# Splitting all eight gate and up blocks of each expert in four pieces, with GpSimd making one half of the down matrix's low part

## The chip, the cores and the metric

The kernel runs on one core of a Trainium2 chip. The metric is device time in microseconds (us) of one execution. The engines are TensorE (PE, with its weight loads as PEld), VectorE (DVE), ScalarE (ACT), GpSimd (POOL) and SyncE (SP); sixteen DMA engines serve the core.

## What is computed

One decoder layer over 512 tokens of width 1024, float32 in and out: two attention branches, a gated merge, and a mixture of experts. The second half of the time goes to the experts, and the change lies there:

```python
scores = sigmoid(h @ w_router)                      # 64 experts, top 8 for each token
hg = einsum('td,edf->tef', xb, w_gate_e)            # per expert: 1024 -> 256
hu = einsum('td,edf->tef', xb, w_up_e)
hmid = silu(hg) * hu * gb[..., None]
routed = einsum('tef,efd->td', hmid, w_down_e)      # 256 -> 1024
out = x1 + routed + swiglu(h, w_gate_s, w_up_s, w_down_s)
```

A token goes to 8 of 64 experts, so an expert has 64 tokens on average; the kernel gathers up to 96 (`SLOTS`) and repeats for more only if an expert has more.

## The kernel before

**Precision by parts.** A float32 matmul takes TensorE two passes (two MATMUL records of one instruction in the trace). The kernel avoids this in most places: it rounds an operand to a high part (type fp32r, made by ScalarE with a Copy) and takes the rest as a low part (VectorE, raw less high), and multiplies high x high, high x low and low x high, three matmuls of one pass.

**Items.** The list of items is four shared-expert tiles (`SH` = 4) and then 64 experts. Weights of an expert are three DMAs of 1 MB from SP (`load_w`, line 459): gate and up into `wgu[slot]`, down into `wd[slot]`, four slots. Slot n is loaded for expert k when the gate and up of expert k-4 are done on TensorE (`gu_psum`), and its down matrix when the low parts of down of k-4 are made (`wd_ready`). SP issues gate, up and down in this order, for one expert after another.

**One expert on TensorE** (`step`, line 1705) is: gate and up of item `it` (`up_i`), turning the gathered rows of item it+1 (`transpose_rows`), the down step of item it-1 (`down_i`, two halves `h` of 512 columns, six matmuls each), turning the middle of `it` (`midT_i`), finding the slots of a later expert (`find_i`). Gate and up together are 8 blocks j of 128 rows, 512 columns wide. In `gate_up_split` (line 1633) the first four blocks (`PLAIN`) are plain float32 matmuls on `xT` and the raw weights, and the last four are split, in two pieces of two blocks (`gu_hi`, `gu_lo`; `xT_hi`, `xT_lo`), each piece 128 x 1024 elements. The pieces have a single buffer.

**ScalarE** (`step`, line 869) for item `it`: high part of piece 0 of the next expert (it waits for TensorE's piece 0 of this one, `gu_part`), `silu`, high part of piece 1 (waits `gu_psum`), high part of the rows `xT_hi`, two copies of y of item it-1 out of PSUM, the high part of the turned middle, and two high parts of the down matrix (`wd_i`, 128 x 1024 each).

**VectorE** (`expert`, line 1358) for expert k: low part of piece 0 of k+1 (line 1269), the product `mid`, low part of piece 1, `xT` and `xT_lo` (lines 1260, 1262), a copy of indices, the low part of the middle (1274), indices and gate (1237, 1238), one-hot (1233), and two low parts of the down matrix (`low_wd`, line 1279).

**GpSimd** (`pair`, line 586) for expert k: scatter of y of expert k into the output with an add (`scatter_k`: waits for both halves of y, for the kept indices and for the landing of the scatter before), then gather for expert k+5. Ahead of each of the two stands `take_turn` (line 553), a 16x1 addition of two SBUF operands that orders the two kinds of DMA.

## Time and profile before

| | |
|---|---|
| median of 3 runs | 1177.14 us (1176.3 to 1178.59) |
| profiled execution | 1175.43 us |
| its span, first to last instruction | 1173.3 us |
| granted TensorE clock, mean | 0.988 |
| busy: PE, PEld | 1141.6 us (97%), 782.6 us (67%) |
| busy: DVE, ACT, POOL | 736.6 (63%), 581.8 (50%), 280.6 us (24%) |
| HBM read, written | 271.40 MB, 29.42 MB |

The page divides the span in 40 slices of 29.3 us and gives each engine's busy share as a digit. A busy share is an average over stages; what a change is worth is read from the timeline of its stage. Matmuls are pipelined, so a matmul's duration is longer than the distance to the next, and costs are taken from distances between starts. The timeline gives, for each run of like instructions, its start, its duration and, in brackets, how long the engine stood idle ahead of it and who ended that. In it L1637 are the plain gate and up matmuls, L1643 the split ones, L1671 and L1650 turns of rows and middle, L1657 down; L808 and L859 are ScalarE's high parts, L1279 and L1269 VectorE's low parts.

### The profile page before, as it was taken

How to read it: one execution, taken by the hardware profiler on the slowest of the kernel's cores; microseconds unless marked ns; L12 is line 12 of the kernel's file. 1: busy time of each engine (PE TensorE's matmuls, PEld its weight loads, DVE VectorE, ACT ScalarE, POOL GpSimd, SP SyncE). 2: the span in 40 equal slices, each digit the busy share in tenths (PEclk: the TensorE clock that was granted, in tenths of full speed). 3: DMA queues.
4: the chain of work that ended last, by engine and by line, in shares of the span. 5: the costliest groups of instructions: out<-in, count | busy, mean ns of one | idle time of the engine just before them, and what ended most of it. 6: DMA issues, size and time to landing. Idle time of an engine off the chain costs nothing.

```text
span 1173.3 us, 17315 instructions
## 1 busy us (share of the span) xinstructions
PE 1141.6 (97%) x5426; PEld 782.6 (67%) x5426; DVE 736.6 (63%) x1317; ACT 581.8 (50%) x1026; POOL 280.6 (24%) x293
## 2 busy tenths in 40 slices
PE   8999999999999999999999999999999999999994
PEld 5889877877774584566666666666666666666662
DVE  6534476577754535476667667666776776677662
ACT  5434365444335211155555655555565555556552
POOL 0221012000000001133333334333333333333321
PEclk7999999999999999999999999999999999999997
DMA  6333222423230467379999999999999999999941
GB/s 202 106 109 108 73 73 64 152 61 99 76 144 19 156 247 287 115 285 368 356 357 359 356 361 351 361 360 350 362 360 360 355 363 359 354 356 359 358 138 26
DMA packets 65605, 284.63 MB, mean 243 GB/s; under 512 B 12515, under 2 KB 15083, under 8 KB 40604
## 3 DMA queue, kind: packets, MB, share of 16 engines
q1 hardware_dynamic: 51228, 250.50, 57.8%
q0 software_dynamic: 14336, 33.59, 12.2%
q8 instruction: 25, 0.41, 0.1%
q14 instruction: 16, 0.13, 0.0%
HBM read 271.40 MB, written 29.42 MB: 256 GB/s over the span
## 4 chain that ended last, share of the span: by engine, by line
PE 88%; DVE 5%; ACT 2%; DMA 1%; issue 1%; POOL 1%; SPq 0%; ACTq 0%; DVEq 0%
PE bank L1473 19%; PE bank L1637 19%; PE bank L1657 16%; PE bank L1643 15%; PE bank L1671 5%; PE bank L1422 2%; PE bank L1630 2%; PE bank L1616 2%; DVE w_lo L970 1%; PE bank L1612 1%; PE bank L1650 1%; ACT arena L730 1%; PE bank L1664 1%; DMA arena<-in_w_out 1%; PE bank L1527 1%
## 5 line engine op out<-in xcount | busy, mean ns | idle before, releaser
L1643 PE MATMUL bank<-gu_parts,xT_parts 128*96 128x512 f32 x768 | 213.9, 427 | 0.0
L556 POOL TENSOR_TENSOR turn<-minus_half 16x1 f32<-16x1 f32 x128 | 104.8, 819 | 439.3 <-DMA out<-arena,idxs 361.5
L1657 PE MATMUL bank<-w_lo 128*96 128x512 f32 (+1 forms) x816 | 204.9, 400 | 3.9 <-issue 3.0
L1643 PEld LDWEIGHTS bank<-gu_parts,xT_parts 128*96 128x96 f32 x768 | 124.0, 161 | 78.6 <-issue 34.1
L1657 PEld LDWEIGHTS bank<-w_lo 128*96 128x96 f32 (+1 forms) x816 | 130.7, 167 | 51.0 <-issue 3.6
L1473 PE MATMUL bank<-w_hi,hT_hi 128*128 128x512 f32 (+1 forms) x320 | 125.5, 392 | 2.9 <-DVE w_lo L970 1.5
L1269 DVE TENSOR_TENSOR gu_parts<-arena_x,gu_parts 128x1024 fp32r<-128x1024 f32 x64 | 78.3, 1223 | 70.0 <-ACT gu_parts L859 68.3
L1473 PE MATMUL bank<-w_hi,hT_lo 128*128 128x512 f32 (+1 forms) x320 | 122.2, 382 | 0.0
L1473 PE MATMUL bank<-w_lo,hT_hi 128*128 128x512 f32 (+1 forms) x320 | 122.2, 382 | 0.0
L1269 DVE TENSOR_TENSOR gu_parts<-arena,gu_parts 128x1024 fp32r<-128x1024 f32 x64 | 78.1, 1221 | 69.0 <-ACT gu_parts L859 69.0
L825 ACT ACTIVATE arena<-bank 96x512 f32<-96x512 f32 x128 | 76.1, 594 | 87.4 <-PE bank L1657 84.1
L1637 PE MATMUL bank<-arena 128*96 128x512 f32 x256 | 116.8, 599 | 0.0
L1637 PE MATMUL bank<-arena_x,arena 128*96 128x512 f32 x256 | 116.8, 599 | 0.0
L859 ACT ACTIVATE gu_parts<-arena_x 128x1024 fp32r<-128x1024 f32 x64 | 67.5, 1055 | 84.1 <-PE bank L1643 84.1
L859 ACT ACTIVATE gu_parts<-arena 128x1024 fp32r<-128x1024 f32 x64 | 67.4, 1055 | 82.8 <-PE bank L1643 80.1
L970 DVE TENSOR_TENSOR w_lo<-arena,w_hi 128x512 fp32r<-128x512 f32 (+1 forms) x112 | 69.1, 667 | 48.0 <-ACT w_hi L642 48.0
L566 POOL DMA_INDIRECT out<-arena,idxs x64 | 95.1, 1486 | 11.5 <-issue 9.5
L1279 DVE TENSOR_TENSOR w_lo<-arena,w_lo 128x1024 fp32r<-128x1024 f32 x66 | 77.6, 1215 | 1.4 <-ACT w_lo L808 1.4
L642 ACT ACTIVATE w_hi<-arena 128x512 fp32r<-128x512 f32 (+1 forms) x112 | 61.3, 605 | 32.1 <-PE bank L1473 20.5
L1279 DVE TENSOR_TENSOR w_lo<-arena_x,w_lo 128x1024 fp32r<-128x1024 f32 x64 | 75.2, 1215 | 1.2 <-ACT w_lo L808 1.2
L1637 PEld LDWEIGHTS bank<-arena_x,arena 128*96 128x96 f32 x256 | 39.4, 164 | 51.1 <-issue 51.1
L1473 PEld LDWEIGHTS bank<-w_hi,hT_hi 128*128 128x128 f32 x320 | 64.4, 201 | 13.5 <-issue 2.1
(189 smaller groups left out, 1792.2 us busy)
## 6 DMA issues: line engine op xcount, KB each, us to landing
arena<-in_w_gate_e SPq DMA_DIRECT2D x32, 1024.0 KB
arena<-in_w_up_e SPq DMA_DIRECT2D x32, 1024.0 KB
arena<-in_w_down_e SPq DMA_DIRECT2D x32, 1024.0 KB, 11.6
arena_x<-in_w_gate_e SPq DMA_DIRECT2D x32, 1024.0 KB
arena_x<-in_w_up_e SPq DMA_DIRECT2D x32, 1024.0 KB
arena_x<-in_w_down_e SPq DMA_DIRECT2D x32, 1024.0 KB, 9.3
arena<-in_w_in SPq DMA_DIRECT2D x14, 1024.0 KB, 5.4
arena<-in_w_gate SPq DMA_DIRECT2D x8, 1024.0 KB, 5.7
```

The lines of the kernel that those rows point to most:

```text
L556: nc.gpsimd.tensor_tensor(turn[:], minus_half[0:16, 0:1], minus_half[0:16, 0:1], ALU.add).then_inc(turns, 1)
L566: pool.indirect_dma_start(out=out_rows, out_offset=bass.IndirectOffsetOnAxis(idx[0:SLOTS, 0:1], 0), in_=y[slot][0:SLOTS, :], in_offset=Non ...
L642: nc.scalar.activation(split_of(w_hi, c, j), raw_of(c, j), ACT.Copy).then_inc(split_hi, 1)
L825: return nc.scalar.activation(y[n][0:SLOTS, h * 512:(h + 1) * 512], psY[h][0:SLOTS, :], ACT.Copy)
L859: nc.scalar.activation(gu_hi[:, :, 2 * c:2 * c + 2, :].rearrange("p g j c -> p g (j c)"), wgu[slot][:, :, j0:j0 + 2, :].rearrange("p g j c ...
L970: nc.vector.tensor_tensor(split_of(w_lo, c, j), raw_of(c, j), split_of(w_hi, c, j).bitcast(f32), ALU.subtract).then_inc(split_lo, 1)
L1269: nc.vector.tensor_tensor(flat(gu_lo, 2 * c), flat(wgu[slot], j0), flat(gu_hi, 2 * c).bitcast(f32), ALU.subtract).then_inc(gu_lo_ready, 1)
L1279: return nc.vector.tensor_tensor(wd_lo[:, :, cols], wd[slot][:, :, cols], wd_hi[:, :, cols].bitcast(f32), ALU.subtract)
L1473: last = nc.tensor.matmul(psD[n % 2][:, 0:chunk_cols(c)], left, right, start=(j == 0 and k == 0), stop=(j == ND - 1 and k == 2))
L1637: nc.tensor.matmul(out_, xT[n][:, j, :], wgu[slot][:, :, j, :], start=(j == 0), stop=False)
L1643: last = nc.tensor.matmul(out_, a[n][:, j, :], b[:, :, j, :], start=False, stop=(j == PLAIN - 1 and i == 2))
L1657: last = nc.tensor.matmul(psY[h][0:rows, :], midT[n][a][:, j, 0:rows], w[b][:, j, h * 512:(h + 1) * 512], start=(j == 0 and k == 0), stop= ...
```

## The change

`PLAIN` and `xT` go. All eight blocks are split, in `CHUNKS` = 4 pieces of two blocks (`PER`); high and low parts are eight pieces of 4 KB a partition, laid into free parts of the arena. Pieces 0 to 2 of the next expert may be rounded once TensorE has used the same piece of this one; piece 3 waits for all of gate and up. `xT_hi` and `xT_lo` are now for all blocks and have one buffer in place of two. SP loads gate and up of a slot when its low parts are made (`gu_lo_ready`). VectorE makes only the first half of the down matrix's low part; GpSimd makes the second (`second_low_wd`), behind the gather in `pair`, and TensorE's second down half waits for it (`wd_second`). The diff, without buffers, semaphores and the part before the first expert:

```diff
@@ sync @@
-                    for reg, v in zip(regs, (SH + k - 3, 2 * (k - 2))):
+                    for reg, v in zip(regs, (CHUNKS * (k - 3), k - 1, k - 3)):
...
-                    sp.wait_ge(gu_psum, read_gu)
+                    sp.wait_ge(gu_lo_ready, read_gu)
                     load_w(n, 0, k)
                     load_w(n, 1, k)
                     sp.wait_ge(wd_ready, read_d)
+                    sp.wait_ge(wd_second, read_second)
                     load_w(n, 2, k)
@@ gpsimd @@
+            def second_low_wd(k, slot):
+
+                pool.wait_ge(wd_hi_ready, 2 * k + 4)
+                nc.gpsimd.tensor_tensor(wd_lo[:, :, 512:1024], wd[slot][:, :, 512:1024], wd_hi[:, :, 512:1024].bitcast(f32),
+                                        ALU.subtract).then_inc(wd_second, 1)
+
             def pair(k, u):
                 scatter_k(k, u, 5 + 2 * k)
                 gather_k(k + 5, (u + 1) % 4, 6 + 2 * k)
+                second_low_wd(k + 1, (u + 1) % 4)
+
+            second_low_wd(0, 0)
...
             for k in range(E - 5, E):
                 scatter_k(k, k % 4, 5 + 2 * (E - 5) + k - (E - 5))
+                if k + 1 < E:
+                    second_low_wd(k + 1, (k + 1) % 4)
@@ scalar @@
-                if c == 0:
-                    after(act, gu_part, k)
-                    act.wait_ge(gu_psum, SH)
+                if c < CHUNKS - 1:
+                    after(act, gu_part, (CHUNKS - 1) * (k - 1) + c + 1)
                 else:
                     act.wait_ge(gu_psum, SH + k)
...
+            def xT_hi_k(k):
                 act.wait_ge(xT_psum, k + 1)
...
+                act.wait_ge(gu_psum, SH + k)
...
+                for c in range(2):
+                    nc.scalar.activation(xT_hi[:, c * HALF:(c + 1) * HALF, :], turned_rows(c), ACT.Copy).then_inc(xT_hi_ready, 1)
 
             def step(it, n, slot, more=True):
                 k = it - SH
                 if more:
-                    gu_hi_k(k + 1, (slot + 1) % 4, 0)
+                    for c in range(CHUNKS - 1):
+                        gu_hi_k(k + 1, (slot + 1) % 4, c)
                 silu_i(it, n, SLOTS)
                 if more:
-                    gu_hi_k(k + 1, (slot + 1) % 4, 1)
-                    xT_hi_k(k + 1, 1 - n)
+                    xT_hi_k(k + 1)
+                    gu_hi_k(k + 1, (slot + 1) % 4, CHUNKS - 1)
@@ vector @@
             def expert(k, u, ix=True, oh=True, xt=True):
 
                 if xt:
-                    gu_lo_k(k + 1, (u + 1) % 4, 0)
+                    for c in range(CHUNKS - 1):
+                        gu_lo_k(k + 1, (u + 1) % 4, c)
                 dve.wait_ge(idx_ready, k + 1)
                 mid_i(SH + k, u % 2, SLOTS, gate[0:SLOTS, u:u + 1])
                 if xt:
-                    gu_lo_k(k + 1, (u + 1) % 4, 1)
-                    xT_k(k + 1, (u + 1) % 2)
+                    xT_k(k + 1)
+                    gu_lo_k(k + 1, (u + 1) % 4, CHUNKS - 1)
...
-                for h in range(2):
-                    dve.wait_ge(wd_hi_ready, 2 * k + 3 + h)
-                    low_wd(u, h).then_inc(wd_ready, 1)
+                dve.wait_ge(wd_hi_ready, 2 * k + 3)
+                low_wd(u, 0).then_inc(wd_ready, 1)
@@ tensor @@
-                for j in range(PLAIN):
-                    nc.tensor.matmul(out_, xT[n][:, j, :], wgu[slot][:, :, j, :], start=(j == 0), stop=False)
-                pe.wait_ge(xT_split, k + 1)
-                for c in range(2):
-                    pe.wait_ge(gu_lo_ready, 2 * k + c + 1)
-                    for j in range(2 * c, 2 * c + 2):
+                for c in range(CHUNKS):
+                    pe.wait_ge(gu_lo_ready, CHUNKS * k + c + 1)
+                    for j in range(PER):
+                        if j == 0 and c % 2 == 0:
+                            pe.wait_ge(xT_split, 2 * k + c // 2 + 1)
                         for i, (a, b) in enumerate(((xT_hi, gu_hi), (xT_hi, gu_lo), (xT_lo, gu_hi))):
...
-                    pe.wait_ge(wd_ready, 1 + h if is_shared(it) else 2 * (it - SH) + 3 + h)
+                    if is_shared(it):
+                        pe.wait_ge(wd_ready, 1 + h)
+                    elif h == 0:
+                        pe.wait_ge(wd_ready, it - SH + 3)
+                    else:
+                        pe.wait_ge(wd_second, it - SH + 1)
```

## Rows read from the trace of the kernel before

**Rows 1.** The page, first lines and slices: busy time, then tenths in 40 slices.
```profile
PE 1141.6 (97%) x5426; PEld 782.6 (67%) x5426; DVE 736.6 (63%) x1317; ACT 581.8 (50%) x1026; POOL 280.6 (24%) x293
...
DMA  6333222423230467379999999999999999999941
```

**Rows 2.** Timeline of one expert: start, duration (us), engine, line, operation, count, idle before.
```profile
640.82 3.65 PE L1637 MATMUL bank<-arena_x,arena 128*96 128x512 f32 x8
...
641.36 2.00 ACT L808 ACTIVATE w_lo<-arena_x 128x1024 fp32r<-128x1024 f32 x2
...
642.09 0.55 DVE L1233 TENSOR_TENSOR arena_x<-iota_b,arena 128x384 bf16<-128x384 bf16 x1
...
642.56 2.35 DVE L1279 TENSOR_TENSOR w_lo<-arena_x,w_lo 128x1024 fp32r<-128x1024 f32 x2
...
643.91 3.33 PE L1643 MATMUL bank<-gu_parts,xT_parts 128*96 128x512 f32 x12
...
647.08 1.02 PE L1671 MATMUL bank<-cst,arena 96*128 96x96 f32 x8
647.12 1.23 DVE L1269 TENSOR_TENSOR gu_parts<-arena,gu_parts 128x1024 fp32r<-128x1024 f32 x1 [2.21 <-ACT gu_parts L859]
647.28 0.38 ACT L818 ACTIVATE arena_x<-bank 96x256 f32<-96x256 f32 x1 [0.19 <-PE bank L1643]
...
647.89 2.99 PE L1657 MATMUL bank<-w_lo 128*96 128x512 f32 x12
648.26 0.47 DVE L1246 SCALAR_TENSOR_TENSOR arena_x<-arena_x,gate,bank 96x256 f32<-96x256 f32 x1
648.51 0.48 ACT L867 ACTIVATE xT_parts<-bank 128x384 fp32r<-128x384 f32 x1
...
650.25 0.55 DVE L1262 TENSOR_TENSOR xT_parts<-bank,xT_parts 128x384 fp32r<-128x384 f32 x1
...
650.71 0.36 PE L1650 MATMUL bank<-cst,arena_x 96*128 96x96 f32 x2
...
650.91 0.59 ACT L825 ACTIVATE arena<-bank 96x512 f32<-96x512 f32 x1 [0.79 <-PE bank L1657]
...
651.08 3.65 PE L1637 MATMUL bank<-arena 128*96 128x512 f32 x8
```

**Rows 3.** Timeline, GpSimd and VectorE: three steps at 643 to 654, and at 519.
```profile
643.70 1.26 POOL L556 TENSOR_TENSOR turn<-minus_half 16x1 f32<-16x1 f32 x1 [6.09 <-DMA out<-arena,idxs]
...
645.12 1.45 POOL L566 DMA_INDIRECT out<-arena,idxs  x1 [0.16 <-issue]
...
646.87 1.00 POOL L560 DMA_INDIRECT arena<-hn_dram,idxg  x1 [0.24 <-issue]
...
653.79 1.43 POOL L556 TENSOR_TENSOR turn<-minus_half 16x1 f32<-16x1 f32 x1 [5.92 <-DMA out<-arena,idxs]
...
519.43 2.35 DVE L1279 TENSOR_TENSOR w_lo<-arena_x,w_lo 128x1024 fp32r<-128x1024 f32 x2
```

**Rows 4.** Timeline, GpSimd: a scatter at 519 and a turn at 1143.
```profile
519.10 4.04 POOL L566 DMA_INDIRECT out<-arena,idxs  x1 [0.57 <-DVE gate L1238]
...
1143.73 0.18 POOL L556 TENSOR_TENSOR turn<-minus_half 16x1 f32<-16x1 f32 x1 [8.27 <-ACT arena L825]
```

**Rows 5.** DMA over 540 to 1110, and landing times in 540 to 580, 1040 to 1080.
```profile
DMA packets 36388, 203.90 MB, mean 358 GB/s; under 512 B 7925, under 2 KB 7925, under 8 KB 15083
...
q1 hardware_dynamic: 23965, 174.50, 81.0%
...
arena<-in_w_down_e SPq DMA_DIRECT2D x2, 1024.0 KB, 7.9
...
arena<-in_w_down_e SPq DMA_DIRECT2D x2, 1024.0 KB, 12.8
```

**Rows 6.** Groups of GpSimd instructions by shape: busy us, mean ns, idle before.
```profile
L549 POOL MEMSET arena<- 128x1024 f32 x4 | 3.6, 952 | 6.1 <-PE bank L1422 6.1
```

**Rows 7.** Windows 1115 to 1125: engines' busy us, granted clock, DMA share, GB/s.
```profile
1115.00:1120.00 5.00, 5.00 (x25) 3.33 (x24) 2.68 (x3) 2.13 (x4) 2.88 (x4) 1.00 1.01 356
1120.00:1125.00 5.00, 5.00 (x21) 2.98 (x20) 3.52 (x8) 3.67 (x7) 0.00 (x0) 1.00 0.83 271
```

**Rows 8.** Timeline of the end: the last expert's gate and up is over here.
```profile
1149.28 2.93 PE L1657 MATMUL bank<-w_lo 128*96 128x512 f32 x12
```

More of the change, by code:

```diff
@@ L181, in layer @@
         with ExitStack() as view_ctx:
-            below, xT_parts, between, gu_parts = (view_ctx.enter_context(nc.sbuf_tensor(name, [P, kb * KB], dt)) for name, kb, dt in (
-                ("below", 32, f32), ("xT_parts", 8, mybir.dt.float32r), ("between", 56, f32), ("gu_parts", 16, mybir.dt.float32r)))
+            _, gu_more, _, xT_parts, _, gu_parts = (view_ctx.enter_context(nc.sbuf_tensor(name, [P, kb * KB], dt)) for name, kb, dt in (
+                ("below", 16, f32), ("gu_more", 4, mybir.dt.float32r), ("beside", 12, f32), ("xT_parts", 8, mybir.dt.float32r),
+                ("between", 48, f32), ("gu_parts", 28, mybir.dt.float32r)))
         arena = sb("arena", [P, 121 * KB])
@@ L498, in _ @@
                 store_base(t)
-            regs = [sp.alloc_register(f"turn_value{i}") for i in range(2)]
+            regs = [sp.alloc_register(f"turn_value{i}") for i in range(3)]
             with sp.Fori(1, E // 4) as m:
@@ L888, in _ @@
                 if it == SH - 1:
[L889 removed]
+                    xT_hi_k(0)
+                    gu_hi_k(0, 0, CHUNKS - 1)
                 midT_i(it, it % 2, P)
[L891 to L893 removed]
+                if it == SH - 2:
+                    act.wait_ge(hn_ready, NT)
+                    act.wait_ge(onehot_ready, 1)
+                    act.wait_ge(logits_psum, 1)
+                    for c in range(CHUNKS - 1):
+                        gu_hi_k(0, 0, c)
+            for c in range(CHUNKS - 1):
+                gu_hi_k(1, 1, c)
             silu_i(SH, 0, SLOTS)
[L895 to L896 removed]
+            xT_hi_k(1)
+            gu_hi_k(1, 1, CHUNKS - 1)
             midT_i(SH, 0, SLOTS)
@@ L1254, in idx_k, with xT_k @@
                 read_idx(slot, idx_ready)
-            def xT_k(k, n):
+            def xT_k(k):
                 dve.wait_ge(xT_psum, k + 1)
-                after(dve, gu_psum, SH + k - 1)
-                turned = [psT[c][:].rearrange("p (j s) -> p j s", j=PLAIN)[:, :, 0:SLOTS] for c in range(2)]
-                nc.vector.tensor_copy(xT[n], turned[0]).then_inc(xT_ready, 1)
-                dve.wait_ge(xT_hi_ready, k + 1)
-                nc.vector.tensor_tensor(xT_lo[n], turned[1], xT_hi[n].bitcast(f32), ALU.subtract).then_inc(xT_split, 1)
+                dve.wait_ge(gu_psum, SH + k)
+                for c in range(2):
+                    dve.wait_ge(xT_hi_ready, 2 * k + c + 1)
+                    half = slice(c * HALF, (c + 1) * HALF)
+                    nc.vector.tensor_tensor(xT_lo[:, half, :], turned_rows(c), xT_hi[:, half, :].bitcast(f32), ALU.subtract).then_inc(xT_split, 1)
             def gu_lo_k(k, slot, c):
-                dve.wait_ge(gu_hi_ready, 2 * k + c + 1)
-                j0 = PLAIN + 2 * c
-                flat = lambda t, j: t[:, :, j:j + 2, :].rearrange("p g j c -> p g (j c)")
-                nc.vector.tensor_tensor(flat(gu_lo, 2 * c), flat(wgu[slot], j0), flat(gu_hi, 2 * c).bitcast(f32), ALU.subtract).then_inc(gu_lo_ready, 1)
+                dve.wait_ge(gu_hi_ready, CHUNKS * k + c + 1)
+                flat = lambda t: t.rearrange("p g j c -> p g (j c)")
+                raw_part = wgu[slot][:, :, PER * c:PER * (c + 1), :]
+                nc.vector.tensor_tensor(flat(gu_lo[c]), flat(raw_part), flat(gu_hi[c]).bitcast(f32), ALU.subtract).then_inc(gu_lo_ready, 1)
             def low_midT(n, rows_):
@@ L1349, in _ @@
             mid_i(3, 1, P, 1.0)
-            xT_k(0, 0)
+            xT_k(0)
+            for c in range(CHUNKS - 1):
+                gu_lo_k(0, 0, c)
             y_shared(2)
             low_midT_i(3, 1, P)
-            for c in range(2):
-                gu_lo_k(0, 0, c)
+            dve.wait_ge(y_ready, 6)
+            gu_lo_k(0, 0, CHUNKS - 1)
             idx_k(3, 3)
@@ L1360, in expert @@
                 if xt:
-                    gu_lo_k(k + 1, (u + 1) % 4, 0)
+                    for c in range(CHUNKS - 1):
+                        gu_lo_k(k + 1, (u + 1) % 4, c)
                 dve.wait_ge(idx_ready, k + 1)
@@ L1682, in up_i @@
                 else:
-                    for k in range(2):
-                        pe.wait_ge(w_in_sem[slot][k], lands(it - SH, 16, slot))
-                    pe.wait_ge(xT_ready, it - SH + 1)
-                    gate_up_split(it - SH, n, slot).then_inc(gu_psum, 1)
+                    gate_up_split(it - SH, n).then_inc(gu_psum, 1)
             def down_i(it, n):
```

50 lines of the change are left out of this document (22 added, 28 removed).

## The prediction

> **What bounds the kernel now.** I began with the page. TensorE is busy for 97% of the span [rows 1], and in the second half, where the 64 experts run, the DMA engines are full in every slice as well [rows 1]. So there are two candidates, and the timeline of one expert has to separate them. In it [rows 2] the first gate-and-up matmul of an expert stands at 640.82 and that of the next at 651.08: a period of 10.26 us, 64 of them, without a hole on TensorE. I write all places below as microseconds after the 640.82 of the expert, k being the expert whose down step runs in that stretch. TensorE's 10.26 us are: gate and up from 0 to 6.26 (647.08 less 640.82), turning the next rows to 7.07, twelve down matmuls to 9.89 (650.71), the turned middle, the slot search and the next start at 10.26 [rows 2].
>
> The DMA side, third: over 540 to 1110 us the weight queue moved 174.50 MB in 570 us [rows 5], 0.306 MB/us, and one expert is 3.146 MB (three loads of 1 MB): 10.28 us per expert. The time from issue to landing of a down matrix grows from 7.9 us early to 12.8 us late [rows 5], so the queue always has a backlog and slowly falls behind TensorE. The kernel has two bounds 0.02 us apart. TensorE sets the end only because four slots of weights let it run ahead of the queue's delay.
>
> The fourth view is GpSimd's timeline, since it gets new work. Its small add `turn` takes 0.18 us at 1143.73 [rows 4] but 1.26 us at 643.70, until 644.96, and 1.43 us at 653.79, until 655.22 [rows 3]; VectorE's pair of 128x1024 subtractions (two SBUF inputs each) runs 642.56 to 644.91 [rows 2]. `turn` arrives during the first of the pair, is not let in between the two, and ends 0.05 us behind the second. The descriptor step of a scatter does the same: it starts at 519.10 and takes 4.04 us in place of 1.45, beside VectorE's pair of 519.43 to 521.78 [rows 3, 4]. So a GpSimd instruction that reads SBUF is kept out while VectorE runs subtractions back to back. The Trainium skill ("SBUF — State Buffer", Who interferes with whom) says that a VectorE instruction with two SBUF inputs and a GpSimd instruction that reads SBUF exclude each other whole; by that rule, the trace agrees.
>
> **The change, part by part.** (1) TensorE. The four plain blocks (8 instructions, two passes each block) go and 12 split matmuls come. Down matmuls of the same width take 2.82 us for twelve (647.89 to 650.71), 0.235 each; the split ones of gate and up measured from the second on are a little closer, 0.23 [rows 2]. So 24 x 0.23 = 5.53 us in place of 6.26: 0.73 us less, and TensorE's own period becomes 9.53 us. Its second down half, which starts after six down matmuls, at 7.07 + 1.44 = 8.51 now, would start at 7.78.
>
> (2) ScalarE gets two more 128x1024 roundings (1.05 each, 0.95 in a train, as two take 2.00) and one more of the rows (0.48) [rows 2]: about 2.5 us on some 6.1, so 8.6 of 9.53. It fits. Its order matters: the two down roundings stand at 0.54 to 2.54 [rows 2], and the first three pieces of the next gate and up follow at once, since TensorE has left their pieces by then (1.4, 2.8 and 4.2). The first piece is rounded at 2.44 to 3.49, the others 0.95 later each.
>
> (3) VectorE gets two more subtractions of gate and up and loses one of down: its sum rises by one of 1.22. The order again: its remaining down subtraction stands at 1.74 to 2.95 (642.56 and one half of the pair), behind a one-hot with two SBUF inputs at 1.27 [rows 2]. Then the three pieces of gate and up run from 3.53 (0.04 behind ScalarE, as 647.12 behind 647.08) in a train of 1.13 + 1.13 + 1.22 = 3.48 us, because ScalarE delivers every 0.95 us and VectorE needs 1.13: the train ends at 7.01 without a gap. By itself VectorE still fits: about 8.4 us of work.
>
> (4) GpSimd gets the 128x1024 subtraction of the second down half, and TensorE waits for it. In GpSimd's order stand ahead of it the turn and the scatter of the expert before, then the turn and the gather. The scatter's condition, y, is complete at 0.42 (650.91 + 0.59 less 651.08 [rows 2]); turn 0.18, and the scatter's descriptors run 0.84 to 2.3. The second turn reads SBUF and meets the one-hot and the down subtraction until 2.95; it ends at 3.0. The gather starts 0.24 later and takes 1.0 [rows 3]: 3.24 to 4.24. Its read passes ahead of the train (it starts 0.29 before it, today 646.87 against 647.12, 0.25, and takes 1.00). The new subtraction stands ready at 4.25, which is 0.7 us behind the train's start. It waits to 7.05.
>
> Its duration T no row shows. The nearest is GpSimd's memset of the same 128x1024, 0.952 us [rows 6], one pass that only writes: the lower bound is 0.95. Two reads and a write one after another give 2.86. I take two passes and the 0.18 of the smallest turn: 2.1 us, an estimate that one read passes beside the write and the other does not, which is also near the middle of the two bounds. The Trainium skill ("GPSIMD Engine Reference", Elementwise — side-by-side cycle accounting) has 4497 ns for 2048 elements, half of which is 2.25 us as an estimate; it would add 0.15 us a period, 9 us in all.
>
> So the second half is ready at 7.05 + 2.1 = 9.15, with the wait's reaction 9.23; TensorE wanted it at 7.78 and stands for 1.45 us. Behind this wait in its queue stand the turned middle, the slot search and the whole next gate and up, so all of it is paid: 9.53 + 1.45 = 10.98 us per expert, 0.72 more than today. ScalarE's y and down roundings move with TensorE, so next time everything stands at the same places and the miss repeats. The fourth gate-and-up subtraction, shut out until 9.15, is wanted a period later: free.
>
> (5) Moved waits. SP now loads gate and up when the low parts are made, a few us earlier, and a down matrix about 5 us later (behind GpSimd); the slots hold more than two experts' lead (20 us) against a landing of 13: nothing. The scatter behind the scatter before: landing takes about 9 us against 10.98: nothing. The four plain-block waits that go were never last (TensorE has no hole [rows 2]). The extra work of ScalarE and VectorE before expert 0: within 1 us either way.
>
> **The sum.** 59 experts run with a gather behind the scatter: 59 x 0.72 = 42.5. The last four have no gather, the subtraction is ready at 2.3 and gets in before the train every other time: 0. First gate and up: -0.7. Last expert, GpSimd in place of VectorE for the second half: +1. Span 1173.3 + 42.8 = 1216.1; the profiled execution lies 2.1 us above its span (1175.43), so 1218.2; the median of the runs lies 1.7 above it (1177.14): **1220 us**.
>
> **The rivals.** *The transfers bound, and the kernel gets faster.* If GpSimd's subtraction is short (T under about 1.4: 7.05 + 1.4 + 0.08 is 0.75 behind 7.78, and 9.53 + 0.75 = 10.28), or gets in between two pieces, the compute period comes under 10.28 and the queue sets the end. It can't go below this: the DMA engines run full to about 1124 (their share is 1.01 in 1115 to 1120 and 0.83 in 1120 to 1125 [rows 7]), the new kernel starts them perhaps 1 us earlier and moves two or three more scatters before that point, so up's last MB lands at about 1122.5. Then three roundings and subtractions (to +4.8), the middle 0.47, the first half of the rows 0.55, 24 matmuls 5.53: gate and up of the last expert end 11.4 later, at 1134; today they end at 1149.3 [rows 8] and the span 24.0 later. 1134 + 24 + 1 = 1159, with 3.8: 1163 us. TensorE alone would give 63 x 0.73 = 46 us, 1131; 30 us of that would be lost to the queue. For it speaks that the miss is only 0.7 us; against it that each term of GpSimd's sequence is a row. The Trainium skill ("SBUF — State Buffer", A bandwidth-pool intuition that's wrong) puts what HBM gives one core at about 358 GB/s. The trace moves 358 over the 570 us [rows 5], and agrees; by that rule too the 10.28 us stand, whatever the engines do.
>
> *VectorE becomes the bound.* If GpSimd is let in behind the first piece, at 4.66, VectorE's train waits 2.1 us, and its work of 8.4 and the 2.1 follow one another: 10.5 us. 59 x 0.24 = 14: about 1192. Against it: in the pair of today the second subtraction always goes first, with 0.3 us between its input and its turn, as here.
>
> *Later still.* If the gather's read misses the train by those hundredths, gather and subtraction both follow it: ready at 10.3, a stall of 2.5, period 12.05: 59 x 1.8 = 106, about 1283.
>
> **How the numbers follow.** The forecast has 0.6, with its own range from T = 1.7 (0.4 x 59 = 24 less, 1196) to T = 2.86 (0.76 x 59 = 45 more, 1265). The transfer-bound case has 0.2 (1155 to 1170), VectorE as the bound 0.1, later still 0.06, and 0.04 for a balance that ends where it is today. The range of 8 in 10 goes from 1158 to 1262: it leaves out the last rival, the top of T and the lowest part of the transfer-bound case. This kernel's measurement can tell 0.2%, 2.4 us, from no change. Faster 0.2, same 0.04, slower 0.76.
>
> **What would show it.** Right: the start of one expert's gate and up to the next is 11.0 us (for T = 2.1); GpSimd's subtraction starts or ends (its record may span the wait, as `turn`'s does) 2 us behind the third VectorE piece; TensorE has a hole of 1.4 us ahead of its second down half, ended by GpSimd; the DMA engines are no longer full (358 x 10.28 / 10.98 = 335 GB/s in all) and landing times stay flat. Wrong: no such hole, a DMA share of full to the end, a period that sits at 9.5 first and at 10.3 once the lead is eaten. Part (1) is right if the second gate-and-up matmul to the last takes 23 x 0.23 us. The step most likely to fail is the 0.7 us miss of the train, then T.

## The result, and the profile after

The changed kernel takes **1239.26 us** (median of 4 runs, 1238.49 to 1250.84) against 1177.28 us for the kernel before on the same chip: a ratio of 1.0549, 95% interval 1.0486 to 1.0611. It is slower by about 62 us. The prediction was 1220 us, with a range of 1158 to 1262, and "slower" at 0.76.

The page of the changed kernel, beside [rows 1] (busy us, share of the span, count; then the chain that ended last):

```profile
span 1236.5 us, 18740 instructions
...
PE 1120.2 (91%) x5682; PEld 820.5 (66%) x5682; DVE 860.3 (70%) x1381; ACT 727.9 (59%) x1218; POOL 539.5 (44%) x357
...
DMA  6234122314220854688999889989899989988951
...
POOL 25%; issue 14%; PE 10%; ACT 2%; POOLq 1%; DMA 1%; DVE 1%; ACTq 0%; DVEq 0%
```

TensorE has fallen from 97% to 91% and no other engine is above 70%. Nothing is full, so a wait sets the time. The chain names GpSimd. The waits of the stretch 600 to 700 us give its size (us in total, times, longest):

```profile
ACT arena L843 <- PE bank L1684: 18.6, 9, 2.1
...
PE bank L1684 <- POOL w_lo L596: 12.1, 9, 1.4
...
DVE gu_parts L1294 <- ACT gu_parts L875: 6.9, 18, 0.6
```

L596 is GpSimd's new subtraction and L1684 the down matmuls: 1.35 us in each expert. The first line is ScalarE waiting for y because TensorE is late. It is an effect and not a cause.

The timeline of one expert of the changed kernel, beside [rows 2]. Its first gate-and-up matmul stands at 659.72, that of the next expert at 670.93. L1669 is gate and up, L1294 VectorE's pieces of gate and up, L1304 its half of down, L563 `turn`, L573 the scatter, L567 the gather.

```profile
659.72 1.62 PE L1669 MATMUL bank<-gu_parts,xT_parts 128*96 128x512 f32 x6
...
660.46 0.18 POOL L563 TENSOR_TENSOR turn<-minus_half 16x1 f32<-16x1 f32 x1 [2.71 <-ACT arena L843]
...
661.00 0.55 DVE L1258 TENSOR_TENSOR arena_x<-iota_b,arena 128x384 bf16<-128x384 bf16 x1
...
661.19 2.82 POOL L573 DMA_INDIRECT out<-arena,idxs  x1 [0.55 <-DVE gate L1263]
...
661.46 1.21 DVE L1304 TENSOR_TENSOR w_lo<-arena_x,w_lo 128x1024 fp32r<-128x1024 f32 x1
...
663.24 1.23 DVE L1294 TENSOR_TENSOR gu_parts<-arena,gu_parts 128x1024 fp32r<-128x1024 f32 x1 [0.56 <-ACT gu_parts L875]
663.56 0.95 POOL L563 TENSOR_TENSOR turn<-minus_half 16x1 f32<-16x1 f32 x1
...
664.38 1.22 DVE L1294 TENSOR_TENSOR gu_parts<-arena,gu_more 128x1024 fp32r<-128x1024 f32 x1
664.66 1.81 POOL L567 DMA_INDIRECT arena<-hn_dram,idxg  x1
...
665.35 1.02 PE L1698 MATMUL bank<-cst,arena 96*128 96x96 f32 x8
665.51 1.22 DVE L1294 TENSOR_TENSOR gu_parts<-arena,gu_parts 128x1024 fp32r<-128x1024 f32 x1
...
666.16 1.60 PE L1684 MATMUL bank<-w_lo 128*96 128x512 f32 x6
...
666.50 2.47 POOL L596 TENSOR_TENSOR w_lo<-arena_x,w_lo 128x1024 fp32r<-128x1024 f32 x1
...
667.04 1.01 DVE L1287 TENSOR_TENSOR xT_parts<-bank,xT_parts 128x384 fp32r<-128x384 f32 x2
...
669.10 1.62 PE L1684 MATMUL bank<-w_lo 128*96 128x512 f32 x6 [1.35 <-POOL w_lo L596]
...
670.93 0.68 PE L1669 MATMUL bank<-gu_parts,xT_parts 128*96 128x512 f32 x2
```

Read it down GpSimd's column, in us after 659.72. The turn takes 0.18. The scatter's step starts at 1.47 and takes 2.82 in place of the 1.45 of [rows 3]: it is kept out while VectorE runs the one-hot and its half of down, until 2.95. The second turn takes 0.95, until the end of piece 0. The gather takes 1.81 in place of 1.00, because piece 1 keeps it out until 5.88. The subtraction stands at 6.78 and is done at 9.25. TensorE would have started its second half at 7.87 (where it stands in experiment 7, with nothing in its way); it starts at 9.38, and the next expert 1.83 later: a **period of 11.21 us**.

**The account.** Between the first expert's start and the last one's lie 705.93 us (499.63 to 1205.56), against 645.94 before (497.12 to 1143.06). Of these 60.0 us, 54 periods of 11.21 in place of 10.26 make 51.1 (605.2 against 554.1); the first six (10.25, 12.55, 11.71, 12.60, 11.30, 11.99) make 8.8; the last three make 0.1. The first expert starts 2.5 us later and the part behind the last start is 0.7 longer. Sum 63.2, and the spans are 1236.5 and 1173.3. In the third of the six, behind holes of TensorE, the granted clock fell to the lower of its two levels (1.2 in place of 2.4 GHz) for 3.4 us (mean 0.57 from 523 to 527, 1.00 before and behind), which can be at most 1.7 of the 8.8; from 600 to 1100 us it is 1.00 in both kernels.

The transfers, over 540 to 1110 us as in [rows 5]:

```profile
DMA packets 33168, 185.35 MB, mean 325 GB/s; under 512 B 7258, under 2 KB 7258, under 8 KB 13840
...
q1 hardware_dynamic: 21740, 158.31, 72.5%
...
arena<-in_w_down_e SPq DMA_DIRECT2D x26, 1024.0 KB, 4.8
```

The DMA engines are no longer full (325 GB/s against 358), and a down matrix lands 4.8 us after its issue, where late in the kernel before it took 12.8.

### The profile page after: what moved, and what is told of

The parts are those of the page before. It is cut to its first block, busy times and chain, and to the rows that moved or that the text cites. A ratio compares the mean times of both kernels' runs of the same rounds, so it can differ in the third digit from the quotient of the medians.

```text
span 1236.5 us, 18740 instructions
## 1 busy us (share of the span) xinstructions
PE 1120.2 (91%) x5682; PEld 820.5 (66%) x5682; DVE 860.3 (70%) x1381; ACT 727.9 (59%) x1218; POOL 539.5 (44%) x357
## 3 DMA queue, kind: packets, MB, share of 16 engines
q0 software_dynamic: 14336, 33.59, 10.9%
## 4 chain that ended last, share of the span: by engine, by line
POOL 25%; issue 14%; PE 10%; ACT 2%; POOLq 1%; DMA 1%; DVE 1%; ACTq 0%; DVEq 0%
POOL w_lo L596 11%; PE bank L1684 8%; POOL arena L567 8%; POOL turn L563 5%; ACT arena L843 2%; PE bank L1669 2%; POOL out L573 1%; DMA out<-arena,idxs 1%; ACT w_lo L840 0%; DVE gate L1263 0%; POOLq L329 0%; PE bank L1698 0%; DVE gu_parts L1294 0%; POOLq L608 0%; DVE idxg L1262 0%
## 5 line engine op out<-in xcount | busy, mean ns | idle before, releaser
L1669 PE MATMUL bank<-gu_parts,xT_parts 128*96 128x512 f32 x1280 | 343.3, 398 | 0.6 <-DVE gu_parts L1294 0.4
L1684 PE MATMUL bank<-w_lo 128*96 128x512 f32 (+1 forms) x816 | 219.5, 407 | 81.7 <-POOL w_lo L596 77.8
L1669 PEld LDWEIGHTS bank<-gu_parts,xT_parts 128*96 128x96 f32 x1280 | 202.2, 162 | 83.0 <-issue 0.9
L1684 PEld LDWEIGHTS bank<-w_lo 128*96 128x96 f32 (+1 forms) x816 | 126.6, 167 | 147.3 <-ACT arena L843 97.4
L573 POOL DMA_INDIRECT out<-arena,idxs x64 | 171.3, 2677 | 31.5 <-issue 22.4
L563 POOL TENSOR_TENSOR turn<-minus_half 16x1 f32<-16x1 f32 x128 | 86.4, 675 | 223.1 <-ACT arena L843 170.5
L1294 DVE TENSOR_TENSOR gu_parts<-arena_x,gu_parts 128x1024 fp32r<-128x1024 f32 x96 | 142.8, 1487 | 23.2 <-ACT gu_parts L875 23.2
L1294 DVE TENSOR_TENSOR gu_parts<-arena,gu_parts 128x1024 fp32r<-128x1024 f32 x96 | 137.3, 1430 | 22.0 <-ACT gu_parts L875 21.9
L567 POOL DMA_INDIRECT arena<-hn_dram,idxg x64 | 108.9, 1702 | 9.6 <-issue 1.1
L875 ACT ACTIVATE gu_parts<-arena_x 128x1024 fp32r<-128x1024 f32 x96 | 101.5, 1058 | 5.5 <-DMA out<-arena 3.1
L875 ACT ACTIVATE gu_parts<-arena 128x1024 fp32r<-128x1024 f32 x96 | 101.5, 1058 | 0.7 <-PE bank L1669 0.6
L1669 PE MATMUL bank<-gu_more,xT_parts 128*96 128x512 f32 x256 | 91.3, 397 | 0.0
L596 POOL TENSOR_TENSOR w_lo<-arena,w_lo 128x1024 fp32r<-128x1024 f32 x32 | 79.2, 2476 | 2.1 <-ACT w_lo L826 1.3
```

Source lines behind the costliest of these rows:

```text
L563: nc.gpsimd.tensor_tensor(turn[:], minus_half[0:16, 0:1], minus_half[0:16, 0:1], ALU.add).then_inc(turns, 1)
L567: pool.indirect_dma_start(out=xg[slot][0:SLOTS, :], out_offset=None, in_=hn_dram, in_offset=bass.IndirectOffsetOnAxis(idxg[slot][0:SLOTS, ...
L573: pool.indirect_dma_start(out=out_rows, out_offset=bass.IndirectOffsetOnAxis(idx[0:SLOTS, 0:1], 0), in_=y[slot][0:SLOTS, :], in_offset=Non ...
L596: nc.gpsimd.tensor_tensor(wd_lo[:, :, 512:1024], wd[slot][:, :, 512:1024], wd_hi[:, :, 512:1024].bitcast(f32), ALU.subtract).then_inc(wd_s ...
L875: nc.scalar.activation(gu_hi[c].rearrange("p g j c -> p g (j c)"), wgu[slot][:, :, PER * c:PER * (c + 1), :].rearrange("p g j c -> p g (j ...
L1294: nc.vector.tensor_tensor(flat(gu_lo[c]), flat(raw_part), flat(gu_hi[c]).bitcast(f32), ALU.subtract).then_inc(gu_lo_ready, 1)
```

## The experiments

Ten kernels were run. The theory to be tested: TensorE waits for GpSimd's subtraction in each expert; it is late because VectorE's subtractions keep GpSimd out, and because it is long itself. The rivals: the transfers, VectorE's own load, and TensorE's new instructions.

**1. VectorE makes both halves again.** The changed kernel with GpSimd's subtraction taken out of `pair` (its calls ahead of the first expert and behind the last scatters go as well).

```diff
                 low_wd(u, 0).then_inc(wd_ready, 1)
+                dve.wait_ge(wd_hi_ready, 2 * k + 4)
+                low_wd(u, 1).then_inc(wd_second, 1)
@@ gpsimd @@
-                second_low_wd(k + 1, (u + 1) % 4)
```

> The changed kernel, but VectorE makes both low parts of the down matrix; GpSimd only scatters and gathers. My theory (the cost is TensorE's wait for GpSimd, whose subtraction stands behind scatter, gather and VectorE's train): VectorE's own chain is 3.5 (three pieces) + 0.45 + 1.0 + 1.2 + 0.1 + 1.1 + 2.35 = 9.7 us, below the 10.28 of the transfers, so the transfers set the end: 1160 to 1175 us. Rival A (the four blocks more overload ScalarE and VectorE by themselves): a period above 10.6, 1200 us or more.

Measured: 1160.05 us (1158.72 to 1171.92), ratio 0.9894 (0.9837 to 0.9951). This kernel is faster than the one before by 1.1% (0.5 to 1.6%). All of the loss, and more, comes with the move of the subtraction to GpSimd. Its experts stand 9.62 us apart from the third to the twenty-eighth; after that the periods are uneven, 9.6 to 11.4, because loads come late. Its DMA slices on the page and the waits of 1000 to 1100 us:

```profile
DMA  5343221412422185459999999999999999999962
...
ACT gu_parts L870 <- DMA arena<-in_w_up_e: 8.6, 6, 1.8
...
ACT gu_parts L870 <- DMA arena_x<-in_w_up_e: 5.1, 3, 2.1
```

**2. Only GpSimd's part of the change.** The kernel before, with the second half of the low part of down moved to GpSimd behind the gather.

```diff
-                for h in range(2):
-                    dve.wait_ge(wd_hi_ready, 2 * k + 3 + h)
-                    low_wd(u, h).then_inc(wd_ready, 1)
+                dve.wait_ge(wd_hi_ready, 2 * k + 3)
+                low_wd(u, 0).then_inc(wd_ready, 1)
@@ gpsimd: pair @@
                 gather_k(k + 5, (u + 1) % 4, 6 + 2 * k)
+                second_low_wd(k + 1, (u + 1) % 4)
```

> The kernel before, with nothing but the second low part of the down matrix moved to GpSimd, behind the gather. Theory: no train of three subtractions stands ahead of it (VectorE's next piece comes at 6.3), it runs from about 4.3 to 6.5, TensorE wants it at 8.5: within 0.3% of 1177. Rival B (GpSimd's subtraction is too slow or too late wherever it stands): a hole ahead of TensorE's second down half and 1190 us or more.

Measured: 1203.95 us (1202.5 to 1205.65), ratio 1.024 (1.0218 to 1.0262). I had expected no change, and this missed. The periods go back and forth between 10.26 and 11.25 us. From the longer kind (timeline; L591 is GpSimd's subtraction, L1282 VectorE's piece of gate and up, L1649 plain gate and up, L1273 a copy of the turned rows that they need):

```profile
693.92 2.40 POOL L591 TENSOR_TENSOR w_lo<-arena_x,w_lo 128x1024 fp32r<-128x1024 f32 x1
...
694.60 2.81 DVE L1282 TENSOR_TENSOR gu_parts<-arena,gu_parts 128x1024 fp32r<-128x1024 f32 x1 [3.34 <-ACT gu_parts L872]
...
699.55 3.65 PE L1649 MATMUL bank<-arena 128*96 128x512 f32 x8 [0.85 <-DVE arena L1273]
```

GpSimd comes first here and holds VectorE out: the piece takes 2.81 us in place of 1.23, and what stands behind it on VectorE is late for TensorE. TensorE's waits name GpSimd nowhere; they name this copy, 23.0 us in 28 times, of the 27.3 us by which the span is longer (1200.6 against 1173.3). So the subtraction costs time in a second way, through VectorE. I had looked for it only as a wait of TensorE. The line of L591 also gives the duration that no row of before had: VectorE stood idle for 3.34 us until 694.60, and where nothing was in its way the subtraction took **2.40 us** (2.42 in the next period).

**3. The subtraction ahead of the gather.**

```diff
                 scatter_k(k, u, 5 + 2 * k)
+                second_low_wd(k + 1, (u + 1) % 4)
                 gather_k(k + 5, (u + 1) % 4, 6 + 2 * k)
-                second_low_wd(k + 1, (u + 1) % 4)
```

> The changed kernel with GpSimd's order scatter, subtraction, gather. If VectorE's train shuts GpSimd out as a whole, as the prediction had it, the subtraction still starts at 7.0 and nothing changes: 1235 to 1242. If GpSimd gets in behind the piece that runs when it asks (as the turn and the gather do in the changed kernel's trace), it runs from about 4.8 to 7.0, TensorE no longer waits for it, but two of VectorE's pieces stand 2.2 us: VectorE's chain is the bound at 10.6 to 10.8, 1203 to 1215 us.

Measured: 1232.37 us (1226.27 to 1238.45), ratio 1.0494 (1.046 to 1.0528). This lies outside both expected ranges. Periods are irregular, 9.6 to 13.7. Two neighbours in its timeline show why: in the first, VectorE's train runs on and keeps the subtraction out, in the second the subtraction gets in and keeps VectorE's piece out.

```profile
697.11 7.04 POOL L596 TENSOR_TENSOR w_lo<-arena_x,w_lo 128x1024 fp32r<-128x1024 f32 x1
...
704.28 1.64 PE L1684 MATMUL bank<-w_lo 128*96 128x512 f32 x6 [1.16 <-POOL w_lo L596]
...
709.64 4.28 DVE L1294 TENSOR_TENSOR gu_parts<-arena,gu_parts 128x1024 fp32r<-128x1024 f32 x1 [0.56 <-ACT gu_parts L875]
709.95 2.87 POOL L596 TENSOR_TENSOR w_lo<-arena_x,w_lo 128x1024 fp32r<-128x1024 f32 x1
```

TensorE's clock stood at its lower level eight times for 3.4 us between 600 and 1200 us (the mean of the whole span is 0.974, against 0.988 before), so a part of this loss, at most some 14 us, is the clock.

**4. The subtraction ahead of scatter and gather.** `second_low_wd` is the first line of `pair`, and of the last four scatters.

> The changed kernel with GpSimd's order subtraction, scatter, gather. The subtraction starts as soon as VectorE's down piece is over (3.0) and shuts out VectorE's train until 5.2. Theory: TensorE's wait for GpSimd goes altogether and VectorE's chain with 2.2 us of standing in it is the bound, 10.6 to 10.9: 1200 to 1220 us. Rival C (the scatter, now 2.2 us later, holds up y and with it TensorE): a wait of ScalarE's y copies for the scatter, and 1239 or more.

Measured: 1219.86 us (1218.49 to 1220.85), ratio 1.0367 (1.0345 to 1.0389), the upper end of the expectation. Periods of 10.90 and 11.04 take turns, with the same two pictures: a piece of VectorE takes 3.85 us beside a subtraction of 2.41, then a subtraction takes 6.68 beside the train, and TensorE waits for it 1.18 us. TensorE's wait was expected to go altogether; it stays in every other expert. Earlier in GpSimd's queue is better by 19 us than behind the gather, and still 43 us slower than before.

**5. Half the subtraction.** GpSimd subtracts 128x512 in place of 128x1024; the other half of its part is left out.

```diff
-                nc.gpsimd.tensor_tensor(wd_lo[:, :, 512:1024], wd[slot][:, :, 512:1024], wd_hi[:, :, 512:1024]...
+                nc.gpsimd.tensor_tensor(wd_lo[:, 0, 512:1024], wd[slot][:, 0, 512:1024], wd_hi[:, 0, 512:1024]...
```

> The changed kernel, but GpSimd subtracts only one of the two 512-column rows of the second half (128x512 in place of 128x1024); the other keeps an old low part, which leaves out a part of the computation. The full one takes 2.2 us behind the lock. Theory (place plus duration make TensorE's wait): ready 1.1 us sooner, the wait falls from 1.35 to 0.3, a period of about 9.9 until the lead over the transfers is eaten, then theirs: 1160 to 1175 us. Rival A' (the periods are long because VectorE's and GpSimd's instructions shut each other out, wherever they end): more than half of the 62 us stays, 1205 or more.

Measured: 1175.3 us (1173.16 to 1177.67), ratio 0.999 (0.9979 to 1.0001), 0.3 us above the expected range. The loss is gone, and the steady period is 10.13 us. Its timeline (this expert starts at 697.74, the next at 707.86):

```profile
702.68 1.80 POOL L567 DMA_INDIRECT arena<-hn_dram,idxg  x1 [0.16 <-issue]
...
704.51 1.40 POOL L596 TENSOR_TENSOR w_lo<-arena_x,w_lo 128x512 fp32r<-128x512 f32 x1
...
706.04 1.62 PE L1684 MATMUL bank<-w_lo 128*96 128x512 f32 x6 [0.26 <-POOL w_lo L596]
...
707.86 1.38 PE L1669 MATMUL bank<-gu_parts,xT_parts 128*96 128x512 f32 x5
```

The subtraction starts at 6.77, as in the changed kernel, and is 1.07 shorter; the period is 1.08 shorter. So between 1.40 and 2.47 us what this instruction takes is paid in full in the period. The start is the same although the scatter stands at 3.18 here and not at 1.47 (its turn waits for the landing of the scatter before): piece 0 keeps the second turn out until 4.78, the gather comes at 4.94 as before, and piece 1 keeps it out.

**6. TensorE doesn't wait for GpSimd.** The second down half takes the low part of the first half, so what it computes is another thing; GpSimd makes its part all the same, and ScalarE waits for it behind its second copy of y.

```diff
-                        pe.wait_ge(wd_second, it - SH + 1)
+                        pe.wait_ge(wd_hi_ready, 2 * (it - SH) + 4)
...
-                        last = nc.tensor.matmul(psY[h][0:rows, :], midT[n][a][:, j, 0:rows], w[b][:, j, h * 512:(h + 1) * 512],
+                        half = h * (1 - b) if rows == SLOTS else h
+                        last = nc.tensor.matmul(psY[h][0:rows, :], midT[n][a][:, j, 0:rows], w[b][:, j, half * 512:(half + 1) * 512],
@@ scalar @@
+                    if h == 1:
+                        after(act, wd_second, it - SH)
```

> The changed kernel; GpSimd still makes the second low part, at the same place and with all 1024 elements, but TensorE's second down half multiplies with the first half's low part instead, so that nothing waits for GpSimd's (a changed computation); ScalarE's next rounding of the second half waits for GpSimd's read. Theory (TensorE's wait is the cost): period 9.6 to 10.0, then the transfers': 1160 to 1170 us. Rival D (GpSimd shutting out VectorE is what costs): VectorE's fourth piece still stands and the period stays above 10.6, 1205 or more.

Measured: 1202.27 us (1198.17 to 1209.82), ratio 1.0228 (1.0183 to 1.0273), between the two expectations. Of the 62 us, 37 go with TensorE's wait, and some 25 stay. Most periods are 9.6 to 10.9, with five of 14.3 to 15.2. In its timeline (L1296 is the piece, L826 ScalarE's rounding of down, L1679 the turned middle):

```profile
649.08 1.06 ACT L826 ACTIVATE w_lo<-arena_x 128x1024 fp32r<-128x1024 f32 x1 [4.83 <-POOL w_lo L596]
...
657.22 0.60 PE L1679 MATMUL bank<-cst,arena_x 96*128 96x96 f32 x2 [4.53 <-DVE arena_x L1273]
...
709.23 2.40 POOL L596 TENSOR_TENSOR w_lo<-arena_x,w_lo 128x1024 fp32r<-128x1024 f32 x1
709.25 3.47 DVE L1296 TENSOR_TENSOR gu_parts<-arena,gu_parts 128x1024 fp32r<-128x1024 f32 x1
```

The windows view of 655 to 660 us (the granted clock is the last number but two):

```profile
655.00:660.00 5.00, 2.78 (x11) 2.14 (x12) 5.00 (x10) 3.06 (x5) 1.73 (x3) 0.61 1.05 361
```

3.47 us for a piece of 1.21: GpSimd holds VectorE here too. But the 25 us aren't its price. The five long periods and the one behind each make 132.7 us together; the other 53 have a mean of 10.19, less than the 10.26 of the kernel before. Each of the five begins with the wait that this experiment added: ScalarE stands 3.7 to 4.8 us for the subtraction, TensorE then stands 4.0 to 4.5 us, and the clock falls to its lower level for 3.4 or 6.8 us (0.61 above, 1.00 before). These ten periods cost 30.7 us over the mean of the others. What GpSimd still costs in the other 53, beside the 9.61 that TensorE takes by itself (experiment 7), is 0.58 each; how much of this is VectorE being held and how much ScalarE's new wait (13.9 us in eight times from 700 to 800 us) isn't settled.

**7 and 8. Small loads.** Experiment 1, and the kernel before, each with 16 columns of one of the two rows of 1024 in the loads of down from expert 4 on; the rest of those matrices isn't loaded and the old content is used.

```diff
-                    load_w(n, 2, k)
+                    sp.dma_start(wd[n][:, 0, 0:16], w_down_e[bass.ds(k, 1)].rearrange(...)[:, 0, 0:16]).then_inc(w_in_sem[n][2], 16)
```

> As e1 (VectorE makes both low parts), but from expert 4 on the down load brings 16 columns of 1024 x 2 in place of 1 MB, so later experts multiply with old down matrices (a part of the data is left out). Theory (in e1 the period is 9.6 for 27 experts and then the transfers' 10.2): 9.62 to the end, some 36 x 0.55 = 20 us less than e1, 1138 to 1144 us. If e1's later periods had another cause (VectorE at 93 to 97%), 1155 to 1160.

> The kernel before with the same small down loads from expert 4 on. Theory (TensorE alone sets its 10.26, the transfers are 0.02 beside it): no change, 1176 within 0.3%. If the transfers already held it up, faster by more than 5 us.

Measured: 1137.64 us (1136.69 to 1139.62), ratio 0.9674 (0.9658 to 0.969), for the first, and 1176.24 us (1174.82 to 1177.78), ratio 0.9994 (0.9984 to 1.0003), for the second. The second came as expected, the first 0.4 us below its range. The kernel before doesn't gain when a third of its weights stays away, so TensorE alone sets its 10.26 us. The kernel of experiment 1 gains 22 us, and its period is 9.61 from the third expert to the last four:

```profile
692.89 1.61 PE L1666 MATMUL bank<-gu_parts,xT_parts 128*96 128x512 f32 x6
...
702.50 1.61 PE L1666 MATMUL bank<-gu_parts,xT_parts 128*96 128x512 f32 x6
```

That is TensorE's own period after the change.

**9. A train of two.** The first seven kernels left open why the subtraction starts at 6.8. The prediction said: it waits for the end of VectorE's train of three pieces. The timeline above says: it is the gather's end. Here VectorE makes piece 2 behind the product and the rows.

```diff
-                    for c in range(CHUNKS - 1):
+                    for c in range(2):
                         gu_lo_k(k + 1, (u + 1) % 4, c)
...
                     xT_k(k + 1)
-                    gu_lo_k(k + 1, (u + 1) % 4, CHUNKS - 1)
+                    for c in range(2, CHUNKS):
+                        gu_lo_k(k + 1, (u + 1) % 4, c)
```

> The changed kernel, but VectorE makes pieces 2 and 3 of the next gate and up behind the product and the rows, so only two subtractions stand in its train instead of three. Nothing is left out. Theory A (what holds GpSimd back is its own queue: the gather is kept out until the end of the second piece, 5.9 us after the start of the expert, and runs to 6.75; the subtraction starts at once and takes 2.40): the subtraction starts at 6.78 as in the changed kernel, the period stays at 11.1 to 11.2 and the time at 1230 to 1240. Theory B (the subtraction waits for the end of the train, as the prediction has it): the train now ends at 5.9, the subtraction starts 0.9 to 1.1 us earlier, the period becomes 10.1 to 10.3 and the time 1175 to 1190.

Measured: 1236.16 us (1231.54 to 1238.22), ratio 1.0497 (1.0473 to 1.052), period 11.12 for most of the experts, with five of 13.1 to 14.1 near both ends. Theory A holds. From its timeline:

```profile
709.54 1.22 DVE L1294 TENSOR_TENSOR gu_parts<-arena,gu_more 128x1024 fp32r<-128x1024 f32 x1
709.82 1.81 POOL L567 DMA_INDIRECT arena<-hn_dram,idxg  x1
...
711.66 2.39 POOL L596 TENSOR_TENSOR w_lo<-arena_x,w_lo 128x1024 fp32r<-128x1024 f32 x1
```

The train is over at 710.76, but the gather, kept out until then, runs to 711.63, and the subtraction starts there. The period is 0.09 us shorter, about the difference of 2.47 and 2.39: in the changed kernel the third piece still costs the subtraction that much, and no more.

**10. A narrow second piece.** VectorE's subtraction of piece 1 takes 16 of 512 columns of each matrix (the rest of that low part is left out).

```diff
+                w_ = slice(0, 16) if c == 1 and not (isinstance(k, int) and k == 0) else slice(0, PER * F)
-                nc.vector.tensor_tensor(flat(gu_lo[c]), flat(raw_part), flat(gu_hi[c]).bitcast(f32), ALU.subtract)...
+                nc.vector.tensor_tensor(flat(gu_lo[c])[:, :, w_], flat(raw_part)[:, :, w_], flat(gu_hi[c]).bitcast(f32)[:, :, w_], ALU.subtract)...
```

> The changed kernel, but VectorE's subtraction of piece 1 takes 16 of 512 columns from expert 1 on (part of the low parts is left out; the matmuls read what stands there, and their number is unchanged). Pieces 0 and 2 are as before. Theory A (the gather is shut out by piece 1 and the subtraction stands behind the gather): the gather runs at 4.9 to 5.95, the subtraction starts at 5.98 or is shut out by piece 2 until 6.75; in the first case it is ready at 8.4, the period is 10.3 and the time 1180 to 1190; in the second the saving is small, period 10.9 to 11.2. Theory B (only the end of the last piece counts): nothing changes, period 11.2, 1235 to 1240. A start at 5.98 with piece 2 taking over 3 us would show that a GpSimd subtraction that comes first holds VectorE instead.

Measured: 1209.33 us (1206.67 to 1212.07), ratio 1.0289 (1.027 to 1.0309). Theory B falls, and the last sentence of the expectation comes true. From its timeline (the expert starts at 703.46, L1295 are the pieces):

```profile
708.22 1.00 POOL L567 DMA_INDIRECT arena<-hn_dram,idxg  x1
708.98 3.77 DVE L1295 TENSOR_TENSOR gu_parts<-arena,gu_parts 128x1024 fp32r<-128x1024 f32 x1 [0.86 <-ACT gu_parts L875]
...
709.25 2.41 POOL L596 TENSOR_TENSOR w_lo<-arena_x,w_lo 128x1024 fp32r<-128x1024 f32 x1
...
711.78 1.62 PE L1685 MATMUL bank<-w_lo 128*96 128x512 f32 x6 [0.29 <-POOL w_lo L596]
```

Nothing keeps the gather out now: it takes 1.00, the subtraction starts at 5.79, and TensorE's wait falls from 1.35 to 0.29. The time is 20 us above the 1180 to 1190 of theory A all the same: the subtraction now holds piece 2, for 3.77 us, and the rows and the product behind it are late for TensorE. Periods are 10.1 to 11.2, with three of 12.0 to 13.7, mean 10.70 (501.47 to 1175.44, 63 periods).

## Why the prediction was right

The side, the cause and the place of the wait came as forecast; the size was 43 us where 62 were measured. Point by point:

**Step 1, TensorE.** Gate and up take 5.63 us (659.72 to 665.35), forecast 5.53: the first matmul of the 24 takes 0.29 to the next, the others 0.23. TensorE's own period was forecast at 9.53; experiment 7 shows 9.61.

**Steps 2 and 3, the train.** The pieces stand at 3.52, 4.66 and 5.79; forecast was 3.53 and then one after another to 7.01, which is their measured end. ScalarE and VectorE fit.

**Step 4, GpSimd's sequence: the right number by a wrong road.** Forecast was a subtraction ready at 4.25 that stands behind the train until 7.05. In the trace it isn't ready before 6.75. Two things were left out. The turn starts 0.32 us behind y (660.46; y is done at 660.14) and not at once, and the scatter 0.55 behind the turn's end and not 0.24. 0.24 is what [rows 3] show ahead of a gather; the one row of a scatter behind a turn that nothing kept out shows 0.57 [rows 4]. Together this puts the scatter beside the one-hot and the down subtraction: it ends at 4.29, not 2.3. And the gather, which by the forecast passes ahead of the train, comes 1.4 us into it and is kept out by piece 1. Once the scatter ends behind the start of piece 0, it doesn't matter how late it is: in experiment 5 it ends at 4.64, and the second turn, kept out until the end of piece 0, puts the gather at 4.94 all the same. Experiments 9 and 10 show that this gather, and not the train's end, sets the start. That 7.05 and 6.78 lie so near each other is luck: the end of the third piece happens to be 0.2 us behind the end of a gather that waited for the second. The prediction knew that a scatter can be kept out (it cites the 4.04 of [rows 4]) and priced this one at 1.45 because its start, 0.84, fell 0.4 us before the one-hot. The error of that start was 0.6.

**The duration T.** Forecast 2.1, bounds 0.95 to 2.86; measured 2.40 alone and 2.47 here. This is the term that was mis-sized, by 0.3 to 0.4 us. The estimate from the Trainium skill ("GPSIMD Engine Reference", Elementwise — side-by-side cycle accounting) was 2.25, nearer, and 0.15 short of the 2.40 measured.

**The period.** Forecast 9.53 + 1.45 = 10.98. TensorE wants the half at 7.87 (experiment 7), 0.09 later than forecast, and gets it at 9.38, 0.15 later than forecast. So it stands for 1.51 us, and the first matmul behind the pause takes 0.08 more to the next: 9.61 + 1.60 = 11.21. Of the 0.23 that the forecast lacks, 0.08 are TensorE's own period. The rest is T (+0.37), the earlier start (6.78 in place of 7.05, -0.27) and the reaction (0.13 in place of 0.08).

**The sum.** 59 x 0.72 = 42.5 was forecast. The 54 steady periods made 51.1. What the sum had no term for is the start: the first six periods made 8.8 us, where 6 x 0.72 = 4.3 was counted for them. There GpSimd and VectorE haven't found their fixed order yet; at 504.76 in the changed kernel a turn of 0.18 takes 3.83 us, through three pieces. The first gate and up, -0.7 in the sum, brought nothing: the first period is 10.25 against 10.29. The first expert's start, at nothing with a doubt of 1 us, came out at +2.5; no run shows why. The last periods at about nothing, and the part behind the last start at +0.7 for a forecast of +1, were near. So of the 20.4 us by which the sum of the spans was short, some 12 are the 54 steady periods (0.95 us each in place of 0.72), 4.5 the first six, 2.5 the first expert's start, and the rest small terms.

**Step 5, the moved waits.** None shows among the waits of a steady expert. The DMA rate was forecast at 335 GB/s for a period of 10.98; it is 325 at 11.21.

**The rivals.** *The transfers bound* was priced at 1163 us; experiment 1, which takes the wait away, gives 1160. Its period bound was too high. In the rows of before the weight queue moves one expert in 10.28 us, and the prediction read this as the queue's limit. But experiment 8 shows that TensorE asked for no more, and experiment 1 moves 177.96 MB from 540 to 1110 us, 10.08 us an expert, and 365 GB/s in all: the 358 that the prediction took for the ceiling isn't one. By 0.20 us an expert the time should have come out some 11 us under the forecast; it is 3 under. No run shows what took the rest, so that 1163 was so near is in part luck. *VectorE becomes the bound* had 0.1 and a price of 1192. It isn't what happens in the changed kernel, but the nearest thing to it happens wherever the subtraction stands otherwise: in experiments 2 and 10, at 1204 and 1209, and in part in 3, 4 and 6. When GpSimd's subtraction gets in ahead of a piece, VectorE is held for what is left of its 2.4 us. The argument against it, that in today's pair the second subtraction always goes first, was right for the place of the changed kernel and says nothing of other places. *Later still* didn't happen.

**What stays open.** Which of the two engines gets in when both stand ready isn't settled. In the steady state of the changed kernel a turn slips in between pieces 0 and 1, which follow each other with no gap (0.95 us in all). In the pair of before [rows 2, 3], at 504.76 and in experiments 3 and 4, VectorE goes on for two to four instructions (turns of 1.26 to 4.49 us in the kernels of this case, subtractions of 6.68 and 7.04). No run separates the conditions. Nor is it known why the scatter follows its turn by 0.55 us here. In the twelve traces it starts about 0.5 us behind most turns of 0.18 us (286 times, against 59 times 0.17) and 0.17 behind nearly all of over 0.6. Here VectorE reads indices and gate in that time, but that isn't needed: in experiment 6 the scatter of 649.96 follows by 0.55 with VectorE idle. Not tried was a subtraction with one operand in PSUM in place of the down half, which might let GpSimd in beside it.

## What to carry to other kernels

Work of the kind given to GpSimd here, while VectorE subtracts with both inputs in SBUF, doesn't stand beside VectorE's work but in line with it: price its own duration, the time for which each of the GpSimd steps ahead of it is kept out, DMA descriptor steps included, and the time for which it keeps VectorE out. Lay those steps out against VectorE's timeline to within the error of their starts; a step that clears the next subtraction by a few tenths isn't clear of it. And look at each part of a change by itself: here the split of gate and up is worth 1.1% (ratio 0.9894) and the move to GpSimd costs 6.6% (1.0549 over 0.9894). And when an experiment takes one wait away and puts another in its place, as experiment 6 does, look for the new wait in the longest periods before reading the rest of the time as the old cause's.

## What the runs showed of the hardware

- GpSimd's float32 subtraction takes 2.40 us for 128x1024 and 1.40 recorded for 128x512 (of which up to 0.24 may be waiting), where VectorE takes 1.21 for 128x1024: twice the time.
- The exclusion works both ways, and on more than arithmetic. The Trainium skill ("SBUF — State Buffer", Who interferes with whom) has the two-input VectorE instruction and the GpSimd instruction that reads SBUF exclude each other; the traces agree (a piece takes 2.81 to 4.28 in place of 1.21). The descriptor steps of gather and scatter are kept out too: 1.81 in place of 1.00, and 2.82 in place of 1.45.
- VectorE instructions with one input in PSUM run beside a GpSimd subtraction: L1287 took 1.01 for two at 667.04, inside the 2.47 of L596, and the same 1.01 in experiment 1, where GpSimd subtracts nothing.
- Holes of TensorE can cost clock as well: in experiment 6, behind a hole of 4.53 us, the granted clock was 0.61 from 655 to 660 us and 0.71 from 660 to 665, and 1.00 in the 55 us before.
